# RWKV's values made mean-free by the product that turns them, and the group norm's mean sum taken out

### What is the reference?

```python
def step(state, inp):                      # state (B, H, v features, k features)
    r_t, w_t, k_t, v_t, a_t, b_t = inp
    sa = jnp.einsum('bhvk,bhk->bhv', state, a_t)
    state = (state * w_t[:, :, None, :] + sa[..., None] * b_t[:, :, None, :]
             + v_t[..., None] * k_t[:, :, None, :])
    return state, jnp.einsum('bhvk,bhk->bhv', state, r_t)
...
y = rwkv7_recurrence(r_h, decay.reshape(hshape), k_h, v_h, -kk, kk * a_h)
mean = jnp.mean(y, axis=-1, keepdims=True)
var = jnp.mean(jnp.square(y - mean), axis=-1, keepdims=True)
y = ((y - mean) * lax.rsqrt(var + RWKV_GN_EPS)).reshape(B, S, D) * ln_gain + ln_bias
bonus = jnp.sum((r_h * k_h * r_k).astype(jnp.float32), axis=-1, keepdims=True) * v_h
y = (y + bonus.reshape(B, S, D)) * g
return y.astype(h.dtype) @ w_o
```

### Which lines change?

The constants get `centre`, the identity less 1/64 within a head; the product that turns RWKV's values uses it in place of `istack`, so the values in the recurrence have zero mean over a head's features, and so has y. The bonus keeps the untouched values. The first sum and DVE's subtraction go; y is copied straight into `post` and squared there. The sum of squares, the only one left, moves from the start of the next first half to the end of the second half, behind the last turning product.

```diff
--- before.py
+++ after.py
@@ -70,7 +70,7 @@
 
 CONST_COLS = {}
 _at = 0
-for _name, _n in (("ident", P), ("ones", P), ("eps", 4), ("rope", 3), ("fold4", 16), ("blk", P), ("istack", C), ("strictT", C), ("inclT", C),
+for _name, _n in (("ident", P), ("ones", P), ("eps", 4), ("rope", 3), ("fold4", 16), ("blk", P), ("istack", C), ("centre", C), ("strictT", C), ("inclT", C),
                   ("level", LEVELS * C), ("level1T", C), ("causal", P), ("reset", S), ("fold", C),
                   ("headsel", GDN_PAIRS * P)):
     CONST_COLS[_name] = (_at, _n)
@@ -100,7 +100,7 @@
             at, n = CONST_COLS[name]
             return cst[:, at:at + n]
 
-        ident, ones, blk, istack = cc("ident"), cc("ones"), cc("blk"), cc("istack")
+        ident, ones, blk, istack, without_mean = cc("ident"), cc("ones"), cc("blk"), cc("istack"), cc("centre")
         strictT, inclT, level1T, causal, reset = cc("strictT"), cc("inclT"), cc("level1T"), cc("causal"), cc("reset")
         eps6, eps12, epsgn = (cc("eps")[:, j:j + 1] for j in range(3))
 
@@ -540,12 +540,12 @@
                         m = mm(o[side(a, c, to), c % 2, c // 2], l[h, c], r[h, c])
                 return m
 
-            def turned(o, src, from_, to, by=None):
+            def turned(o, src, from_, to, by=None, with_=istack):
 
                 for c in range(NCH):
                     for a in range(2):
                         h = side(a, c, from_)
-                        m = mm(o[side(a, c, to), c % 2, c // 2], src[h, c], istack[h] if by is None else by[h, c])
+                        m = mm(o[side(a, c, to), c % 2, c // 2], src[h, c], with_[h] if by is None else by[h, c])
                 return m
 
 
@@ -750,12 +750,6 @@
                 at = SUM_SLOTS[rw] if rw or m > -2 else [4]
                 for s in range(14):
                     next(walk, None)
-                    if s == 0 and rw and 1 <= m <= count:
-                        if m + 1 < count:
-                            pe.wait_ge(xt_ready, 6 * n + 1)
-                        if m + 1 < count:
-                            pe.wait_ge(atok_ready, n + 1)
-                        post_sum(4 + 2 * (m - 1) + 2, 1, 5)
                     if s < 10:
                         next(level, None)
                     if s == at[0] and 1 <= m < (count + 1 if rw else count):
@@ -791,7 +785,7 @@
                     turned(two(bank(4 if rw else 5)), LTs, rw, rw).then_inc(at_out, 1)
                     if rw:
                         pe.wait_ge(rk_ready, n + 2 - GDN_PAIRS)
-                        turned(duo(2), chunks(vf), False, True).then_inc(vs_out, 1)
+                        turned(duo(2), chunks(vf), False, True, with_=without_mean).then_inc(vs_out, 1)
                     fill(1)
                     if levelled:
                         pe.wait_ge(wts_ready, n + 1)
@@ -813,11 +807,10 @@
                         fill(1)
                     if levelled:
                         pe.wait_ge(wts_ready, n + 1)
-                    if coming and rw:
-                        pe.wait_ge(atok_ready, n + 2)
-                    elif coming:
+                    if coming and not rw:
                         pe.wait_ge(xs_ready, 5 * (n + 1) + 1)
-                    post_sum(4 + 2 * m + 1 if rw else m + 1, 0, 5)
+                    if not rw:
+                        post_sum(m + 1, 0, 5)
                 if coming:
                     pe.wait_ge(xs_ready, 5 * (n + 1) + 1)
                     if rw:
@@ -825,6 +818,10 @@
                     else:
                         pe.wait_ge(atok_ready, n + 2)
                     turned(duo(0 if rw else 2), Xs, rw, not rw).then_inc(at_out, 1)
+                if here and rw:
+                    if coming:
+                        pe.wait_ge(atok_ready, n + 2)
+                    post_sum(4 + 2 * m + 2, 1, 5)
                 fill(8 * KT)
 
             def last_products(tiles, ks):
@@ -1401,7 +1398,7 @@
                 if here:
                     dve.wait_ge(y_out, n)
                     if rw:
-                        y = two(chunks(sq[:, 0]))
+                        y = two(chunks(post))
                         do(dve.tensor_copy(y[:, 0], bank(4)[:, 0:4]))
                         do(dve.tensor_copy(y[:, 1], bank(4)[:, 4:8]))
                         do.tell(tt(y[:, 1], y[:, 1], bank(5)[:, 0:4], ALU.add), post_sq, 4 + m * 2 + 1)
@@ -1800,8 +1797,6 @@
                 do.tell(ts(spare[:, 0:1], egC[n % 3][:, 0:1], 1.0, None, ALU.mult), r1_ready, n)
 
             def rwkv_centre(i):
-                dve.wait_ge(post_ss, 4 + i * 2 + 1)
-                do(stt(post, PS[:, 5, :], -1.0 / C, sq[:, 0], ALU.mult, ALU.add))
                 do.tell(tt(sq[:, 1], post, post, ALU.mult), post_sq, 4 + i * 2 + 2)
 
             def rwkv_settle(i):
@@ -2189,7 +2184,7 @@
                 do.tell(fn(S1, S1, ACT.Exp), gates_ready, GDN_PAIRS + 2 + i + 1)
 
             def rwkv_settle(i):
-                act.wait_ge(post_ss, 4 + i * 2 + 2)
+                act.wait_ge(post_ss, 4 + i + 1)
                 rsqrt(rs[:, 1], PS[:, 5, :], 1.0 / C, epsgn, post_rs, i + GDN_PAIRS + 1)
 
             pairs(RWKV_PAIRS, GDN_PAIRS, True, rwkv_copy, rwkv_prepare, lambda i: None, rwkv_settle,
@@ -2269,6 +2264,7 @@
     put("ones", np.ones((P, P)))
     put("blk", np.kron(np.eye(2), np.ones((C, C))))
     put("istack", j == i)
+    put("centre", (j == i) - 1.0 / C)
     put("strictT", j < i)
     put("inclT", j <= i)
```

### Where does the old version spend its time?

How to read it: one execution, slowest core, us unless ns; L and a number is a source line. 1 busy time by engine, 2 the same in 40 slices (tenths; PEclk the granted TensorE clock), 3 DMA queues, 4 the chain that set the end, 5 groups by cost and what they waited for, 6 DMA issues and landing times.

```text
span 1907.2 us, 39323 instructions
## 1 busy us (share of the span) xinstructions
PE 1795.0 (94%) x16733; PEld 1246.1 (65%) x16733; DVE 1161.8 (61%) x2059; ACT 502.4 (26%) x912; POOL 42.8 (2%) x56
## 2 busy tenths in 40 slices
PE   6999989989999999999999999999878899999998
PEld 2455455454488888888635555555553588888887
DVE  3555474655768787888655555555635776556663
ACT  2523322463123330000223333333310323220001
POOL 0000000100100000000000000000000000000000
PEclk8899989899999999999899999999989899999999
DMA  8211101202726664443111110111203243333331
GB/s 317 66 46 46 35 5 30 89 1 87 222 72 173 175 177 126 128 128 107 37 47 39 38 39 27 36 39 50 91 2 102 65 128 82 89 89 89 89 89 67
DMA packets 212809, 160.33 MB, mean 84 GB/s; under 512 B 13080, under 2 KB 200091, under 8 KB 211612
## 3 DMA queue, kind: packets, MB, share of 16 engines
q1 hardware_dynamic: 201756, 115.88, 21.3%
q0 software_dynamic: 10880, 41.95, 6.5%
HBM read 155.70 MB, written 2.10 MB: 83 GB/s over the span
## 4 chain that ended last, share of the span: by engine, by line
PE 81%; DVE 11%; ACT 3%; DMA 3%; issue 2%; SPq 0%; DVEq 0%; ACTq 0%
PE PS L533 80%; DMA arena<-in_w_mod_dram 3%; DVE arena L1224 1%; DVE arena L1351 1%; ACT arena L2096 1%; ACT hT L1869 1%; ACT arena L2110 1%; DVE arena L1441 0%; DVE arena L1365 0%; DVE arena L1358 0%; DVE arena L1355 0%; DVE arena L1409 0%; DVE arena L1813 0%; DVE arena L1810 0%; DVE hT L1814 0%
## 5 line engine op out<-in xcount | busy, mean ns | idle before, releaser
L533 PE MATMUL PS<-arena 64*64 64x64 f32 (+5 forms) x11480 | 1079.4, 288 | 67.3 <-DVE arena L1365 11.5
L533 PEld LDWEIGHTS PS<-arena 64*64 64x64 f32 (+3 forms) x11480 | 748.1, 151 | 422.7 <-issue 244.4
L533 PE MATMUL PS<-hT,arena 128*128 128x256 f32 (+3 forms) x1904 | 566.5, 452 | 13.6 <-ACT hT L1869 7.3
L533 PEld LDWEIGHTS PS<-hT,arena 128*128 128x128 f32 (+2 forms) x1904 | 360.5, 194 | 154.8 <-issue 97.7
L1646 DVE TENSOR_TENSOR arena<-arena,PS 128x256 f32<-128x256 f32 x280 | 117.8, 421 | 133.4 <-PE PS L533 127.8
L2143 ACT ACTIVATE arena<-arena 128x256 f32<-128x256 f32 x128 | 53.3, 416 | 256.3 <-DVE arena L1646 256.3
L2124 ACT ACTIVATE arena<-PS 128x256 f32<-128x256 f32 x40 | 15.4, 384 | 350.1 <-PE PS L533 350.1
L1224 DVE SCALAR_TENSOR_TENSOR arena<-arena,cond 128x256 f32<-128x256 f32 x192 | 93.1, 485 | 6.9
L1613 DVE TENSOR_TENSOR arena<-arena 128x512 f32<-128x512 f32 x64 | 44.3, 692 | 81.3 <-PE PS L533 75.3
L1365 DVE SCALAR_TENSOR_TENSOR arena<-arena,PS 128x64 f32<-128x64 f32 x84 | 23.5, 280 | 101.4 <-PE PS L533 99.9
L533 PEld LDWEIGHTS PS<-cst,arena 64*64 64x64 f32 (+2 forms) x2752 | 62.0, 136 | 14.8 <-issue 12.3
(11 more groups left out here) (260 smaller groups left out, 1231.1 us busy)
## 6 DMA issues: line engine op xcount, KB each, us to landing
arena<-in_w_mod_dram POOLq DMA_DIRECT2D x40, 1024.0 KB, 7.7
arena<-in_w_up_dram SPq DMA_DIRECT2D x128, 256.0 KB, 4.4
arena<-in_w_down_dram SPq DMA_DIRECT2D x128, 256.0 KB, 3.8
arena<-in_w_in_dram SPq DMA_DIRECT2D x19, 512.0 KB, 4.0
arena<-in_w_mod_dram SPq DMA_DIRECT2D x8, 1024.0 KB, 17.0
arena<-in_w_out_dram SPq DMA_DIRECT2D x4, 1024.0 KB, 6.5
arena<-in_rwkv_w_r_dram SPq DMA_DIRECT2D x8, 512.0 KB, 3.9
arena<-in_rwkv_w_k_dram SPq DMA_DIRECT2D x8, 512.0 KB, 3.8
```

The source lines that it names most:

```text
L533: return pe.matmul(o, l, r, start=first, stop=last)
```

### How long did it take before?

| | |
|---|---|
| time, median of 3 (lowest to highest) | 1908.69 us (1905.9 to 1909.28) |
| span of the profiled execution, on the profiler's clock | 1907.2 us |
| busy share of the span: PE, DVE, ACT | 94%, 61%, 26% |
| chain that ended last: PE, DVE, ACT | 81%, 11%, 3% |
| outputs of the RWKV pairs, first to last (copies of y) | 1101.8 to 1457.7 us, some 51 us a pair |
| PE busy in 1208 to 1258 us (a middle pair), clock share | 48.30 of 50 us, 1.00 |
| PE busy in 1360 to 1410 us (a late pair), clock share | 39.52 of 50 us, 0.90 |

### Faster or slower?

The kernel now needs 0.74% less time.

The changed kernel took 1891.13 us (1889.69 to 1896.7, 4 runs) against 1907.3 us (1900.48 to 1909.28, 4 runs): 16.2 us less by the medians, ratio 0.9926 with a 95% interval of 0.9908 to 0.9944, which is 11 to 18 us of 1907.

What follows compares the result with a forecast made beforehand. The prediction took TensorE to bound the pairs with projections left and the wait for the norm to lie on the chain in the last two; 6 + 2 + 2.6 = 10.6 us off 1908.7 gave 1898 us, between 1894 and 1903.

Steps and rivals of the forecast that it cites:

- The busy pairs lose about 1 us of TensorE work each: First six pairs, where TensorE sets the pace: one sum over heads fewer saves about 1 us each, some 6 us.
- DVE's subtraction counts for nothing there, and the remaining sum waits for nothing: Busy pairs: subtraction lies beside a busy TensorE; square there by 1219, sum comes up behind turned products ending after 1222.
- The sixth pair is one of the busy ones, 1 us: Sixth pair, counted among the first six: TensorE does about 1 us less with one sum gone.
- In the seventh pair 2 us, since other products filled part of the 2.71 us between the two sums: Last pair but one: wait for the norm is on the chain; sum of squares takes the first sum's place, saving 2 us.
- In the last pair 2.6 us: Last pair, first sum to ScalarE's root, 3.85 us unhidden: one 1.13 us sum and 0.1 handover remain, about 2.6 us go.
- Slower through waits at the square: DVE reaches the square late in busy pairs; TensorE stands 2 us in each of eight pairs, about 1914 us; chance 0.02.

### Why was the prediction right in direction and too small?

The main cause of the gain: in each of RWKV's eight pairs one 128x512 product for the mean is gone from TensorE's path, with DVE's subtraction behind it, and the one sum left stands where it delays less. By the distances of like points in the traces this is 14.7 us: 5.7 for the five busy pairs, 2.4 for the sixth pair, 3.8 for the seventh, 2.7 for the last. (The fifth pair's 0.9 us is read from a program that is the changed one up to there, since the changed kernel's profile was partly at half clock, 1.2 GHz, in that pair.) In the seventh and the last pair, where too few other products are left to cover it, a round from TensorE to DVE and back had stood on the path. Put back by parts, it came out alike: with both old sums in the first five pairs the kernel was 8.0 us faster than before, with both in the last three 5.0 us. Putting the one sum back to where the second had stood cost 4.5 to 5 us by the traces, so about two thirds of the gain are the removal and one third the place.

- *The busy pairs lose about 1 us of TensorE work each.* Right, a little small: the copies of y came from 54.97 to 53.78 us, 1.19 a pair. With one idle product put in where the first sum had stood they went to 54.64, so 0.86 is the product itself. The remaining third is the place: with the one sum back between 64x64 products they stood at 54.12, 0.34 more than with the sum at the end of the half, ahead of other 128x512 products.
- *DVE's subtraction counts for nothing there, and the remaining sum waits for nothing.* Right: in a middle pair the square ended at 1215.08, the sum started at 1219.18.
- *The sixth pair is one of the busy ones, 1 us.* This step failed. No projection is left there and both old sums lay on the path, while the new one runs as ScalarE copies the inverse: from y to DVE's first mask of the next half 12.69 us became 10.29, and they were 12.69 again with the old sums back in the last three pairs. Of the 2.4 us the removed product has 1.3, measured with an idle product in its place; with the one sum back where the second had stood, 0.6 us returned besides what a stretch at half clock cost that execution. So the place has between 0.6 and 1.1 us.
- *In the seventh pair 2 us, since other products filled part of the 2.71 us between the two sums.* Mis-sized: 3.82 us. Of that, 1.07 us is the first step of the pair's walk on DVE, which stood behind the subtraction and the square in DVE's fixed order; 0.86 is the second sum. The other 1.9 us lie mostly in the half clock, to which the forecast gave nothing: behind TensorE's 1.21 us wait for the square, the sum took 0.7 us more and the products behind it 1.0 us more than at full clock; that the wait caused it is not shown. The 39.01 us between the last two copies of y came back exactly where the old sums were put back in the last three pairs, and were 35.18 where they were put back in the first five.
- *In the last pair 2.6 us.* Right: 2.73 us, from y to the last write of `hT`.
- *Slower through waits at the square.* In no busy pair did the sum wait for it.

So the forecast was 6 + 2 + 2.6 = 10.6 us, the 6 being 1 us for each of the first six pairs. The traces say 5.7 + 2.4 + 3.8 + 2.7, which is 14.7 before rounding. The time missed 1898 us by 7.0 us: 4.1 are these terms, 1.4 the start, since the forecast was counted from 1908.7 us and the kernel before ran at 1907.3 beside the changed one, and 1.5 are not separated from the scatter of the runs, whose times lie 7 to 9 us apart for one and the same kernel. The measured ratio gives 14.1 us with 11 to 18 as its interval; the medians' 16.2 lie within that.

Much of that scatter is TensorE's clock: over the 59 runs of the six kernels, a kernel's time goes by about 1.4 us for each 0.001 of its mean granted clock. Put to one clock by that line, which is an estimate, the mean times are 13.5 us apart for the change, 7.9 with the old sums in the first five pairs and 6.2 with them in the last three. The idle product then costs 7.0 us, and the sum put back 4.5: all within some 1 us of what the traces gave.

The rival reading, that TensorE's clock gave the gain and not the removed work, holds only for some 1.7 us of the seventh pair and for what single executions differ by. The profiled execution of the changed kernel even had more half clock than the one before: the copies of y of the fifth and the sixth pair stood 59.59 us apart in it, and 53.78 in a program that is the same up to there. That is why its span is only 12.3 us shorter.

### What carries over to other kernels?

Before a per-stage saving is multiplied by the number of stages, look at which stages still have filler: the stages at the end of a pipeline can gain whole rounds between engines, here 2.4 to 3.8 us against 1.2 in a filled stage. A linear operation that a later step needs (here the subtraction of a mean) can be folded into a constant operand of a product that is there anyway, where all between the two is linear. Put what is left of it where the engine waits for another one, beside products of its own shape. And before the distance of two points in single traces is put down to a change, compare the granted clock of that stretch: here one distance of 42 us moved by 3.6 us with the old sums still in it.

### What did the runs show of the hardware?

- A 128x512 product in f32 costs 0.86 us of TensorE's time at the full 2.4 GHz clock (two instructions, 0.43 us apart); at the half clock, 1.2 GHz, its instructions start 0.85 us apart. Standing between 64x64 products (54.12 us a pair), the sum costs the pair 0.34 us more than ahead of other 128x512 products (53.78).
- The half clock followed a wait of 1.21 us on TensorE in both traces that had the wait at that place in the seventh pair (before, and with the old sums in the last three pairs), and did not show on the products there in the other four. That the wait caused it is suggested, not shown. The Trainium skill, "TensorE: Matmul & The Clock Gate", Part 1, says that the gate passes half or all of the clock's pulses by how busy the engine has lately been; the two spacings agree with the half and the whole.
- The Trainium skill, "TensorE: Matmul & The Clock Gate", Part 2, says that products stay in program order and only weight loads are pulled ahead. The trace agrees for the products: while the old second sum of the seventh pair waited 1.21 us for the square, two projection products (four instructions) that needed nothing from it stood behind it.
- Half-clock stretches differ from execution to execution of one program: mean granted clocks lay between 0.965 and 0.971 for the kernel before, with 1908.8 to 1910.6 us at 0.965 and 1898.5 us at 0.971. A difference of 10 us between two single executions of this kernel says little without the clock beside it.
